# Convolution output centred ahead of the attention projection, value slots of two samples, two pairs scored ahead of the loop

**Trace summary.** The page is one execution under the profiler, slowest core; times in us unless marked ns, Lnnn a source line. Parts: engine busy times, 40 slices in busy tenths (PEclk is TensorE's granted clock), DMA queues, the critical chain, the costliest instruction groups (busy, mean ns, idle before and its releaser), DMA issues.

```text
span 1511.1 us, 22202 instructions
## 1 busy us (share of the span) xinstructions
PE 1424.3 (94%) x6871; PEld 667.0 (44%) x6872; DVE 628.8 (42%) x1379; ACT 283.1 (19%) x702; POOL 183.2 (12%) x205
## 2 busy tenths in 40 slices
PE   8988898987899899999999999999999999999996
PEld 6776786334775333333333333333333333333333
DVE  0498998897324332332322323233232232323224
ACT  1102011433201312111211211121121121112111
POOL 1345520000000000100100110000010011001000
PEclk9999999787999899999999999999999999999998
DMA  8799996695930899999999999889999999999843
GB/s 275 233 360 379 378 309 240 234 394 203 349 120 33 338 366 418 418 417 418 417 418 417 418 417 417 335 349 418 419 417 418 417 418 417 417 418 418 353 205 140
DMA packets 148145, 526.78 MB, mean 349 GB/s; under 512 B 21317, under 2 KB 62846, under 8 KB 115323
## 3 DMA queue, kind: packets, MB, share of 16 engines
q1 hardware_dynamic: 112300, 389.69, 66.1%
q0 software_dynamic: 34816, 134.23, 22.4%
q10 hardware_dynamic: 991, 2.40, 0.4%
HBM read 522.83 MB, written 4.40 MB: 349 GB/s over the span
## 4 chain that ended last, share of the span: by engine, by line
DMA 43%; PE 42%; DVE 4%; DVEq 4%; SPq 3%; issue 2%; ACT 1%; POOL 0%; POOLq 0%; ACTq 0%
DMA ring<-in_w_down 26%; DMA ring<-in_w_gate_up 13%; PE pb L895 12%; PE pb L540 9%; PE pb L915 8%; DVEq L1367 3%; PE pb L844 2%; DMA ring<-in_cache_v 2%; PE pb L636 2%; PE pb L878 1%; SPq L268 1%; SPq L266 1%; PE pb L750 1%; DVE S_smp L1361 1%; PE pb L903 1%
## 5 line engine op out<-in xcount | busy, mean ns | idle before, releaser
L895 PE MATMUL pb<-ring,v_nat 128*64 128x512 f32 x2176 | 511.3, 601 | 10.8 <-DMA ring<-in_w_gate_up 9.4
L895 PEld LDWEIGHTS pb<-ring,v_nat 128*64 128x64 f32 x2176 | 144.0, 137 | 276.6 <-issue 256.3
L915 PE MATMUL pb<-ring,proj 128*64 128x512 f32 x1088 | 251.0, 597 | 12.9 <-DMA ring<-in_w_down 12.0
L540 PE MATMUL pb<-xT,ring 128*128 128x264 f32 x1024 | 244.2, 402 | 12.9 <-DMA ring<-in_w_in 11.7
L540 PEld LDWEIGHTS pb<-xT,ring 128*128 128x128 f32 x1024 | 202.4, 199 | 52.9 <-issue 14.5
L493 POOL DMA_DIRECT2D ring<-in_w_down x128 | 91.9, 718 | 1021.9 <-PE pb L915 858.8
L1072 ACT COPY v_nat<-pb 128x512 f32<-128x512 f32 (+1 forms) x108 | 63.0, 586 | 643.0 <-PE pb L844 338.9
L915 PEld LDWEIGHTS pb<-ring,proj 128*64 128x64 f32 x1088 | 73.1, 136 | 159.9 <-issue 130.1
L1747 DVE TENSOR_TENSOR xT<-xT,pb 128x264 f32<-128x264 f32 x256 | 92.7, 424 | 92.9 <-PE pb L878 92.9
L1704 DVE COPY v_nat<-pb 128x512 f32<-128x512 f32 x34 | 23.5, 692 | 192.1 <-PE pb L895 192.1
L844 PE MATMUL pb<-proj,v_nat 128*64 128x512 f32 x408 | 94.7, 597 | 0.7 <-DVE v_nat L1642 0.7
(11 more groups left out here) (297 smaller groups left out, 959.9 us busy)
## 6 DMA issues: line engine op xcount, KB each, us to landing
ring<-in_w_gate_up SPq DMA_DIRECT2D x256, 1024.0 KB, 16.1
ring<-in_w_down POOLq DMA_DIRECT2D x128, 1024.0 KB, 16.3
ring<-in_cache_k SPq DMA_DIRECT2D x64, 512.0 KB, 6.2
ring<-in_cache_v SPq DMA_DIRECT2D x64, 512.0 KB, 8.5
ring<-in_w_in SPq DMA_DIRECT2D x28, 1024.0 KB, 8.8
ring<-q_scratch SPq DMA_DIRECT2D x8, 512.0 KB, 8.1
ring<-in_w_attn_proj SPq DMA_DIRECT2D x4, 1024.0 KB, 12.4
ring<-in_w_out SPq DMA_DIRECT2D x4, 1024.0 KB, 11.6
```

The costliest lines, as they stand in the source:

```text
L540: last = mm(pb[m % 2][:, 0:TOK], w[:, k, (m % 2) * P:(m % 2 + 1) * P], src[:, k, :], start=(k == 0), stop=(k == KT - 1))
L895: last = mm(pb[b][half * CAP:(half + 1) * CAP, :], lhs, ring[:, place, c0:c0 + 512], start=c == 0, stop=c == KT - 1)
L915: last = mm(pb[b][half * CAP:(half + 1) * CAP, :], act_buf[:, 2 * k + t, :], ring[:, place + k, c0:c0 + 512], start=k == 0 and t == 0, sto ...
```

**Old kernel.**

| what | value |
|---|---|
| time, median of 3 runs | 1513.37 us (1513.0 to 1515.65) |
| profiled execution | 1512.65 us, span 1511.1 us |
| TensorE busy (matmul) | 1424.3 us, 94% |
| VectorE busy | 628.8 us, 42% |
| ScalarE busy | 283.1 us, 19% |
| mean HBM traffic | 349 GB/s |
| chain that ended last | DMA 43%, TensorE 42%, VectorE 4% |

**Reference program.**

```python
proj = x @ w_in                       # q | k | v | forget | GLU value | GLU gate | gate_attn | gate_conv
att  = forgetting_attention(q, k, v)  # 16 heads x 64; samples: paged cache_k, cache_v
u    = u_val * sigmoid(u_gate)
conv = silu(layer_norm(causal_depthwise_conv(u, width=31)))     # norm over the 1024 channels
mix  = (sigmoid(g_attn) * (att @ w_attn_proj) + sigmoid(g_conv) * (conv @ w_conv_proj)) @ w_out
h    = layer_norm(ALPHA * x + mix)
y    = layer_norm(ALPHA * h + experts(h))   # top 4 of 32 experts, each 8 MB gate/up and 4 MB down
```

**Patch.** Three things move. The queue loads a value slot with one page of each of two samples, where it held two pages of one sample; slots are waited for and set free in two halves of a step. The scores of pairs 0 and 1, their statistics and their exponentials come ahead of the loop, between the last rounds of the first two convolution tiles, and each reciprocal is taken after two of a step's four rounds. The first moment sums and the subtraction of the mean come ahead of the attention projection, the second ones after two of its eight tiles. In the queue, the loads of w_out alternate with those of w_conv_proj, and the first chunks of gate/up follow both.

```diff
@@ -331,8 +331,16 @@
 
             def load_values(i):
 
-                for a in range(4):
-                    load_pages(vpages, 2 * a + i // 4, i % 4, 4 + 4 * (i % 2) + a, i // 2 + (0 if i % 2 else K_USES))
+                for j in range(4):
+                    buf = 4 + 4 * (i % 2) + j
+                    sp.wait_ge(free[buf], i // 2 + (0 if i % 2 else K_USES) + 1)
+                    for side in range(2):
+                        s, g = 2 * (2 * (j % 2) + side) + i // 4, 2 * (i % 4) + j // 2
+                        pid = sp.value_load(page_ids[0:1, s * NPG + g:s * NPG + g + 1], min_val=0,
+                                            max_val=cache_k.shape[1] - 1)
+                        sp.dma_start(ring[:, buf, side * D:(side + 1) * D],
+                                     vpages[bass.ds(pid, 1), :, :].rearrange("o p n -> (o p) n"))\
+                            .then_inc(full[buf], 16)
 
             load_values(0)
             sp.wait_ge(sem["scores_done"], NS)
@@ -370,12 +378,17 @@
             sp.dma_start(bd_nat, b_down[0, :, :]).then_inc(sem["late_loaded"], 16)
             for line, par in ((ln_g, ln2_g), (ln_b, ln2_b)):
                 sp.dma_start(line, row(par)).then_inc(sem["ln2_loaded"], 16)
-            for c in range(4):
+            def load_out(c):
                 sp.wait_ge(free[4 + c], K_USES + V_USES + 1)
                 sp.dma_start(ring[:, 4 + c, :].rearrange("p (k n) -> p k n", k=KT),
                              proj_w[2][:, :, 256 * c:256 * (c + 1)]).then_inc(full[4 + c], 16)
+
+            load_out(0)
             for c in range(4):
                 load_w(proj_w[1][:, :, 256 * c:256 * (c + 1)], SEC + 1, c)
+                if c < 3:
+                    load_out(c + 1)
+            for c in range(4):
                 sp.wait_ge(free[8 + c], V_USES + 1)
                 load_chunk(gate_up(0, c), 8 + c)
             for c in range(4):
@@ -626,17 +639,17 @@
                 group, slots = i // 4, 4 + 4 * (i % 2)
                 if i % 4 == 0 and not odd and group:
                     pe.wait_ge(sem["own_masked"], group)
-                if not odd:
-                    for a in range(4):
-                        pe.wait_ge(full[slots + a], 32 * (i // 2 + 1) + (0 if i % 2 else 32 * K_USES))
+                for j in range(2 * odd, 2 * odd + 2):
+                    pe.wait_ge(full[slots + j], 32 * (i // 2 + 1) + (0 if i % 2 else 32 * K_USES))
                 g = 2 * (i % 4) + odd
                 for half in range(2):
                     for a in range(4):
-                        v = ring[:, slots + a, odd * D + half * 512:odd * D + (half + 1) * 512]
+                        c0 = a % 2 * D + half * 512
+                        v = ring[:, slots + 2 * odd + a // 2, c0:c0 + 512]
                         last = mm(pb[5 + half][32 * a:32 * a + 32, :], S_smp[:, g, 32 * a:32 * a + 32], v,
                                   start=g == 0, stop=False)
-                        if odd and half:
-                            last.then_inc(free[slots + a], 1)
+                        if a % 2 and half:
+                            last.then_inc(free[slots + 2 * odd + a // 2], 1)
                 if g == NPG - 1:
                     for half in range(2):
                         for a in range(4):
@@ -691,9 +704,10 @@
             pe.wait_ge(sem["proj_used"], 2 + 8 * SEC)
             pe.wait_ge(sem["forget_rows"], 1)
             scores(0)
+            scores(1)
             pe.wait_ge(sem["sample_exps"], 1)
             for i in range(NS):
-                if i + 1 < NS:
+                if 0 < i < NS - 1:
                     scores(i + 1)
                 values(i, 0)
                 turn_probs(i)
@@ -713,21 +727,19 @@
             mm(pb[0][:, 0:SH], onesm, part, start=True, stop=True).then_inc(sem["peak_moved"], 1)
             turn_own_heads(1)
 
-            pe.wait_ge(sem["att_done"], 1)
-            pe.wait_ge(sem["smp_out"], 3)
-            project(attT, SEC, sem["gated"], 0, range(0, 5))
-
             pe.wait_ge(sem["conv_done"], 3)
             for k in range(KT):
                 last = mm(pb[6][:, 0:TOK], onesm, y_conv[:, k, :], start=(k == 0), stop=(k == KT - 1))
             last.then_inc(sem["moments_mm"], 1)
-            project(attT, SEC, sem["gated"], 0, range(5, 7))
+            pe.wait_ge(sem["att_done"], 1)
+            pe.wait_ge(sem["smp_out"], 3)
+            project(attT, SEC, sem["gated"], 0, range(0, 2))
 
             pe.wait_ge(sem["norm_helped"], 1)
             for k in range(KT):
                 last = mm(pb[7][:, 0:TOK], onesm, squares[:, k, :], start=(k == 0), stop=(k == KT - 1))
             last.then_inc(sem["moments_mm"], 1)
-            project(attT, SEC, sem["gated"], 0, range(7, 8))
+            project(attT, SEC, sem["gated"], 0, range(2, 8))
 
             pe.wait_ge(sem["late_loaded"], 16 * LATE_LOADS)
             for a in range(4):
@@ -1180,9 +1192,11 @@
 
             exps(0)
             for i in range(NS):
+                if i == 0:
+                    exps(1)
                 divide(i)
                 copy_probs(i)
-                if i + 1 < NS:
+                if 0 < i < NS - 1:
                     exps(i + 1)
                 act.wait_ge(sem["prompt_read"], i + 1)
                 copy(attT[:, i, 0:SEQ], pb[4][:, 0:SEQ]).then_inc(sem["oT_copied"], 1)
@@ -1457,11 +1471,6 @@
             dve.wait_ge(sem["peak_moved"], 2)
             tt(S_smp[:, :, :], S_smp[:, :, :], pb[3][:, 0:SH].unsqueeze(1).to_broadcast([P, NPG + 1, SH]),
                ALU.subtract).then_inc(sem["peak_steps"], 1)
-            conv_rounds(0, 2, range(12, 16))
-            conv_end(0, 2)
-            dve.wait_ge(sem["sample_exps"], 1)
-            v.tensor_reduce(part, S_smp[:, :, :].rearrange("p g n -> p n g"), X, ALU.add)\
-                .then_inc(sem["peak_steps"], 1)
 
 
             def keep_samples(group):
@@ -1500,15 +1509,30 @@
                 if d == 15:
                     conv_end(tile, 3)
 
-            statistics(0)
-            done = 0
-            for i in range(NS):
+            def reciprocals(i):
+
                 dve.wait_ge(sem["exps"], i * 2 + 2)
                 v.reciprocal(psums[i % 2], psums[i % 2]).then_inc(sem["recips"], 1)
+
+            conv_rounds(0, 2, range(12, 13))
+            statistics(0)
+            conv_rounds(0, 2, range(13, 14))
+            statistics(1)
+            reciprocals(0)
+            conv_rounds(0, 2, range(14, 16))
+            conv_end(0, 2)
+            dve.wait_ge(sem["sample_exps"], 1)
+            v.tensor_reduce(part, S_smp[:, :, :].rearrange("p g n -> p n g"), X, ALU.add)\
+                .then_inc(sem["peak_steps"], 1)
+            for i in range(NS):
+                if 0 < i < NS - 1:
+                    statistics(i + 1)
+                late_round(4 * i)
+                late_round(4 * i + 1)
                 if i + 1 < NS:
-                    statistics(i + 1)
-                for done in range(LOOP_ROUNDS * i, LOOP_ROUNDS * (i + 1)):
-                    late_round(done)
+                    reciprocals(i + 1)
+                late_round(4 * i + 2)
+                late_round(4 * i + 3)
                 if i % 4 == 3:
                     mask_own_heads(i // 4)
                 if i == 4:
@@ -1524,6 +1548,9 @@
                 tt(attT[r, :, SEQ:TOK], o_smp[r, :, :].rearrange("p s k -> p k s"), rs[r, :, :, a], ALU.mult)
             dve.drain().then_inc(sem["smp_out"], 1)
 
+            dve.wait_ge(sem["moments_mm"], 1)
+            stt(y_conv, pb[6][:, 0:TOK].unsqueeze(1).to_broadcast([P, KT, TOK]), -1.0 / D, y_conv,
+                ALU.mult, ALU.add).then_inc(sem["norm_steps"], 1)
             dve.wait_ge(sem["gates"], 1)
 
             def branch(m, use):
@@ -1537,17 +1564,7 @@
                     branch(m, SEC)
                     tt(g_att[:, m, :], g_att[:, m, :], pb[m % 2][:, 0:TOK], ALU.mult).then_inc(sem["gated"], 1)
 
-            rest = list(range(LOOP_ROUNDS * NS, 32))
-            for n in rest[0:1]:
-                late_round(n)
-            for m in range(5):
-                attention_gate(range(m, m + 1))
-                for n in rest[1 + (len(rest) - 1) * m // 5:1 + (len(rest) - 1) * (m + 1) // 5]:
-                    late_round(n)
-            dve.wait_ge(sem["moments_mm"], 1)
-            stt(y_conv, pb[6][:, 0:TOK].unsqueeze(1).to_broadcast([P, KT, TOK]), -1.0 / D, y_conv,
-                ALU.mult, ALU.add).then_inc(sem["norm_steps"], 1)
-            attention_gate(range(5, 7))
+            attention_gate(range(0, 2))
             dve.wait_ge(sem["moments_mm"], 2)
             ts(pb[7][:, 0:TOK], pb[7][:, 0:TOK], 1.0 / D, EPS, ALU.mult, ALU.add).then_inc(sem["norm_steps"], 1)
             dve.wait_ge(sem["norm_helped"], 2)
@@ -1555,7 +1572,7 @@
             fence()
             tt(y_conv, y_conv, pb[7][:, 0:TOK].unsqueeze(1).to_broadcast([P, KT, TOK]), ALU.mult)\
                 .then_inc(sem["norm_steps"], 1)
-            attention_gate(range(7, 8))
```

(1 more changed line is left out.)

**Forecast.** VectorE was taken to set the pace where the change acts. The loop was credited with almost nothing, the stretch behind it with 5.7 us, kept through the experts: 1513.4 - 5.7 = 1507.7 us, range 1503.5 to 1511.

**Outcome.** Run time stayed within half a per cent, down by 0.15%.

The kernel became faster by 0.15%: 1511.49 us median of 12 runs (1507.71 to 1515.0) against 1513.36 us (1511.59 to 1516.41), ratio 0.9985 with a 95% interval of 0.9978 to 0.9992. The medians lie 1.9 us apart. The forecast was 1507.7 us, 5.7 us faster, so the time lies 0.5 us outside the range of 1503.5 to 1511 us.

A forecast was written before the change was run, and what follows sets the result against it.

The forecast's parts named there:

- The term for the loop: In the loop up to VectorE's last mask: list only reordered, mask ends near 366.35 us as before, almost nothing gained.
- The head start of TensorE: Ahead of the loop: scoring pairs 0 and 1 early lets TensorE start on the values some 7 us sooner.
- the sum: Behind the mask: own-heads products 1.86 us, first moment sums 3.72, then 35.35 and 2.66; convolution projection at about 409.8 us.
- That pages do not set the pace: In the loop: VectorE sets the pace, not page transfers; from 330 to 360 us it is busy 28.82 of 30.
- The stretch behind the loop: From the last mask to the convolution projection: one moment group of 3.72 us goes, and the projection starts 5.7 us earlier.
- That the experts keep the gain: Behind the convolution projection: the whole expert-weight stream shifts with it and keeps the 5.7 us.
- The named way to the other side: In the loop: late value pages reach VectorE through the exponentials; some 11 us of page waits would give about 1519 us.

**Why the prediction was wrong: the loop was not free.**

**The main cause.** The change gained only 1.9 us because two of its parts work against each other. Behind the loop, from the end of VectorE's last mask to the first output product, 5.9 us are gone (81.7 to 75.7 us). But with two pairs scored ahead of the loop VectorE, which in the changed kernel sets the loop's end, waits 6.2 us for scores where its score waits and a reciprocal had cost 3.2 us, and another 0.7 us at a later reciprocal: counted from one and the same subtraction, its last mask ends 3.8 us later. With these pairs scored in the loop again and the reciprocals back in their places, the rest of the change kept, the kernel took 1506.1 us, ratio 0.995; with the pairs still early but VectorE's remaining convolution rounds moved into those waits, 1507.8 us, ratio 0.9961.

**The step that failed.** The prediction said that VectorE's list is only reordered, that its last mask therefore ends near 366.35 us as before, and credited the loop with almost nothing. The work was indeed the same: without its waits the stretch from the subtraction of the peak to the last mask is 109.9 to 110.3 us in the traces of all six kernels. But an order also fixes where an engine waits. Before, the last four rounds of the first two convolution tiles and a reduction stood between the first score products and their reading, so the first pair's scores were long there. The change moved most of that work behind the statistics, and VectorE waited 2.23, 1.66, 0.39 and 1.89 us for four halves that TensorE scored back to back. The term for the loop should have been +3.8 us, not 0.

**What the clock had in it.** TensorE's granted clock was 1.00 for the first half, which took 1.69 us, and 0.54, 0.50 and 0.50 for the others, which took 2.92, 3.15 and 3.15 us, although TensorE was busy throughout. An estimate from these rows: with all four halves at 1.69 us VectorE would have waited some 2.7 us and not 6.2 (2.23 us for the first half and 0.42 us for the second, as in the two variants whose second half still ran at 1.00; the other two would have been there in time). So more than half of these waits hangs on the lower clock. No run changed the clock alone; moving VectorE's work into the waits hid nearly all of them with the last two halves still at 0.69 and 0.50.

**The head start of TensorE was too large.** It was put at some 7 us. The first value product began at 268.22 us against 270.22 us, 2.9 us sooner counted from the subtraction, since scoring two pairs one half after the other took TensorE 11 us (257.31 to 268.22). That was enough for what the sum used it for: TensorE finished turning the convolution's output before the mask ended, and started the own-heads products 0.05 us behind it, not 1.87 us. A larger head start would have gone into waiting, as TensorE waited 7.5 us for the first mask and 6.3 us for the last one.

**That pages do not set the pace was right.** TensorE's 11.6 us of waits for value pages are gone after the change, and the loop got longer. With slots of one sample again, 7.8 us of them returned and the kernel took 1509.5 us, no slower than with the change.

**The stretch behind the loop was right in its path, with its sizes off.** Mask to convolution projection was forecast to lose 5.7 us (its own terms add up to 409.9, not 409.8 us, so 5.6) and lost 4.8 us (49.1 to 44.3 us). Two misses nearly cancel there. From the mask's end to the attention projection the sum had some 5.6 us and the trace has 9.2: the own-heads products took 3.57 us instead of 1.86 at a granted clock of 0.50, and the first moment sums 5.85 us instead of 3.72 at 0.64. From there to the end of the bias turns the sum had 35.35 us and the trace has 32.6, because the projection now ran at 1.00; before, it had paid the like price itself (80 matmuls in 20.84 us, at 0.86). That the total came near is in part luck. The 6.3 us that TensorE stood idle ahead of these products are not shown to be the reason: with the pairs scored in the loop it did not idle directly ahead of them, and the two groups took 2.45 and 6.55 us. The convolution projection, from its start to the first output product, gained 1.1 us that was not in the sum (32.5 to 31.4 us; granted clock 0.91 before, 0.95 after).

With the moment sums, the centring and the order of the loads behind the loop put back, the kernel took 1516.8 us: these are what pays. How much of that is the centring and how much the loads is not shown.

**That the experts keep the gain was right in the medians.** Subtraction to first output product is 2.1 us shorter, against 1.9 us between the medians; with the pairs scored in the loop 6.5 us (194.95 against 188.42 us), against 7.9 us (1514.05 and 1506.12 us). It does not hold for every execution: in the one traced with the pairs in the loop, 2.8 us were lost again behind the first output product.

**The named way to the other side** was that late pages reach VectorE through the exponentials and the earlier reciprocals. It was there only as one wait of 0.73 us, and ahead of it stood the mask of the first four samples' values, not a page.

**What to carry to other kernels.**

Where one engine is busy almost without gaps, the end of the stretch is its own work plus its waits. Reordering its list can then cost time though no work is added: each operation that reads another engine's fresh result should keep enough independent work between it and its releaser. Work pulled ahead on an engine that is not the bottleneck may pull its reader's waits ahead too. Test the parts of such a change one by one: here the centring with its new order of loads gained, the early scoring lost as it was ordered, and the two-sample slots showed no gain. The Trainium skill, "Perfetto Trace Analysis", section Optimization Strategy, says to look for gaps between slices on the engine being optimised and for what would end them. The traces agree on where to look: filling 6.2 us of gaps on VectorE down to 0.8 us ended its last mask 5.3 us sooner.

**What the runs showed of the hardware.**

Most of the early scores ran at TensorE's lower clock, although TensorE was busy almost without a gap. This is the stretch of 15 us after the projections in the kernel after (busy us of PE, PEld, DVE, ACT, POOL, then the granted clock, DMA share and GB/s):

```profile
257.00:272.00 15.00, 14.69 (x41) 5.67 (x42) 8.51 (x23) 5.58 (x21) 0.00 (x0) 0.58 0.00 1
```

In TensorE's timeline the first matmul group of a half took 0.91 us in the first half and 1.64 us in the third, near the ratio of 2.4 to 1.2 GHz:

```profile
257.31 0.91 PE L677 MATMUL pb<-asc,ident 16*128 16x384 f32 x2 [0.77 <-ACT proj L1084]
...
261.92 1.64 PE L677 MATMUL pb<-asc,ident 16*128 16x384 f32 x2
```

Before the fall it ran projection matmuls on 128 partitions, stood idle for 0.77 us, and then ran score matmuls on 16 and 64 partitions without a pause. The Trainium skill, "TensorE: Matmul & The Clock Gate", section What's actually happening, says that a gate sets the array's clock by how busy TensorE has lately been; this row does not bear that out by the busy time that the profile counts, as TensorE was busy 14.69 of 15.00 us while the clock fell. The measurement decides; what made it fall is not shown. The slower scores lengthened VectorE's waits: with value slots of one sample again the kernel kept the upper clock for one half more, and VectorE waited 0.42 us for the second half instead of 1.66 us.
